# Own x and own weights loaded behind the first chunk of x, and the sample's values in four column groups

### What does this kernel compute?

```python
hn = rms_norm(x, g_pre_mix)
z, xbc, dt_raw, q, k, v = jnp.split(hn @ w_in, IN_SPLITS, axis=-1)
xbc, conv_new = causal_conv(conv_buf, xbc, conv_w, conv_b)
...
dt = jax.nn.softplus(dt_raw.astype(f32) + dt_bias.astype(f32))
...
v = v.reshape(bsz, l, ATT_HEADS, ATT_V_DIM)
v_all = jnp.concatenate([v_past.astype(dtype), v], axis=1)
```

### What does the change do?

Loads: weight 0 comes first, then both halves of the first chunk of x, weights 1 and 2 and the second chunk; the own x and the two first own weights follow them. TensorE first multiplies the matrix of ones by itself 26 times, into a bank that is overwritten later; then come the units of weights 0, 1 and 2, and the own sum and the two own weights after the second chunk's unit of weight 1. ScalarE and VectorE take their pieces in the same new order. The two first weights of the values are loaded two own weights earlier. The block with the sample rows becomes 8 float32 products of 32 rows (16 of them samples), each on the weight as loaded, spread over four groups of 32 columns of the array ("groups"), and a later product that adds the four groups ("sum"); in the first half 8 small ones for dt are added.

```diff
-        D_BANK = [6, 7] * (N_D // 2)
-
-        TM = [(n, jj, t) for jj, n in enumerate((I_VA, I_VB)) for t in (6, 7, 8, 0, 1, 2, 3, 4, 5)]
+        D_BANK = [7, 6] + [6, 7] * (N_D // 2 - 1)
+
+        OWN_PART = -1
+        x_no = {0: 1, OWN_PART: 2, 1: 3, 2: 4}
+
+        TM = [(n, jj, t) for jj, n in enumerate((I_VA, I_VB)) for t in (6, 7, "groups", 0, "sum", 1, 2, 3, 4, 5)]
+        NU = len(TM) // 2
 
         TM_S = len(TM) - 3
-        TMB = [6 + i % 2 if i < NT else (2, 5 if i < TM_S else 3)[i % 2] for i in range(len(TM))]
+        TMB = [6 + i % 2 if i < NU else (2, 5 if i < TM_S else 3)[i % 2] for i in range(len(TM))]
...
+                if n in (I_MK, I_MK + 1):
+                    sp.wait_ge(tm_mm, 3)
+                if n in (I_MK + 3, I_MK + 4):
+                    sp.wait_ge(tm_mm, NU + 3)
...
-            sp.dma_start(flat(g("XO")[:]), xo).then_inc(ld["xo"], 16)
-            direct(0)
             n = 4 * CH_PAST[0]
+            weight(0)
             sp.dma_start(flat(g("X0")[:, 0:4, :]), xT[:, 0:n]).then_inc(ld["x0a"], 16)
-            weight(0)
             sp.dma_start(flat(g("X0")[:, 4:8, :]), xT[:, n:2 * n]).then_inc(ld["x0b"], 16)
-            direct(1)
-            sp.dma_start(g("cvs")[:], sconv).then_inc(ld["state"], 16)
             weight(1)
             weight(2)
             sp.dma_start(flat(g("X1")[:]), xT[:, x_at[1]:x_at[1] + KT * CH_PAST[1]]).then_inc(ld["x1"], 16)
+            sp.dma_start(flat(g("XO")[:]), xo).then_inc(ld["xo"], 16)
+            direct(0)
+            direct(1)
+            sp.dma_start(g("cvs")[:], sconv).then_inc(ld["state"], 16)
...
+            weight(I_VA)
+            weight(I_VA + 1)
             sp.wait_ge(dp_mm, 6)
             direct(8)
             direct(9)
-            for n in range(I_VA, I_VB):
+            for n in range(I_KB, I_VB):
...
-                w, x, wait = ((wh(0), "NH", (x_hi, half + 1)), (wh(0), "NL", (x_lo, half + 1)), (wl(0), "NH", lo_no[0]))[part]
+                w, x, wait = ((wh(0), "NH", (x_hi, half + 1)), (wl(0), "NH", lo_no[0]), (wh(0), "NL", (x_lo, half + 1)))[part]
...
-            direct(0)
-            own_stat()
-            for part in range(3):
-                first_unit(0, part)
-            first_unit(1, 0)
-            direct(1)
-            first_unit(1, 1)
-            first_unit(1, 2).then_inc(pj_mm, 1)
+            for _ in range(26):
+                mm(B[7][:, 0:P], ones[:, :], ones[:, :], start=True, stop=True)
+            for half in range(2):
+                for part in range(3):
+                    m = first_unit(half, part)
+            m.then_inc(pj_mm, 1)
             proj(1, 0)
-            pe.wait_ge(x_rs, 1)
             proj(2, 0)
             proj(0, 1)
             proj(1, 1)
             stat(0)
+            own_stat()
+            direct(0)
+            pe.wait_ge(x_rs, x_no[0])
+            direct(1)
+            pe.wait_ge(x_rs, x_no[OWN_PART])
             proj(0, 2)
+            pe.wait_ge(dp_ev, 1)
+            proj(1, 2)
             stat(1)
-            pe.wait_ge(dp_ev, 2)
-            proj(1, 2)
             stat(2)
...
+            def value_groups(n, jj, out):
+
+                for k in range(KT):
+                    q = heads_row(k % 4)
+                    m = mm(out[q, 0:256], g("xs")[:, k, :], raw(n + k // 4)[:, 256 * (k % 4):256 * (k % 4) + 256], start=(k < 4), stop=(k >= 4))
+                if not jj:
+                    for k in range(KT):
+                        m = mm(out[heads_row(k % 4), 256:VC], g("xs")[:, k, :], g("wdr")[:, k, :], start=(k < 4), stop=(k >= 4))
+                m.then_inc(tm_mm, 1)
...
+            def value_sum(jj, out):
+
+                m = mm(out[0:DS, 0:256], g("sel")[:], g(f"V{jj}")[:, T_S, :], start=True, stop=True)
+                if not jj:
+                    m = mm(out[0:DS, 256:VC], g("sel")[:], g("dsum")[:], start=True, stop=True)
+                m.then_inc(tm_mm, 1)
...
-            act.wait_ge(ld["xo"], 16)
-            act_f(g("sqo")[:], g("XO")[:], ACT.Square).then_inc(x_sq, 1)
             act.wait_ge(ld["vec"], 16)
+            high(0)
             x_high(0, 0)
-            high(0)
             x_high(0, 1)
-            act.wait_ge(x_stat, 1)
-            rstd(g("rs")[:, W - CB:W], B[5][:, 0:CB], eps6, 1.0 / D, x_rs)
             high(1)
             high(2)
             x_square(0)
             x_high(1, 0)
             x_high(1, 1)
+            act.wait_ge(ld["xo"], 16)
+            act_f(g("sqo")[:], g("XO")[:], ACT.Square).then_inc(x_sq, 1)
             x_square(1)
             x_high(2, 0)
             x_high(2, 1)
             x_std(0)
+            act.wait_ge(x_stat, x_no[OWN_PART])
+            rstd(g("rs")[:, W - CB:W], B[2][:, 0:CB], eps6, 1.0 / D, x_rs)
...
+                        act_f(g("dsum")[:], B[TMB[i]][:, 256:VC], ACT.Copy)
+                    act_f(g(f"V{jj}")[:, T_S, :], B[TMB[i]][:, 0:256], ACT.Copy).then_inc(tm_ev, 1)
+                    return
...
+                    b, r = B[TMB[i]][0:DS, :], g("rtk")[0:DS, T_S:T_S + 1]
+                    if not jj:
+                        act_f(g("dts")[0:DS, SH * T_S:SH * T_S + SH, 0], b[:, 256:VC], ACT.Copy, scale=r)
+                    act_f(g(f"V{jj}")[0:DS, T_S, :], b[:, 0:256], ACT.Copy, scale=r).then_inc(tm_ev, 1)
+                    return
...
+            low(0)
+            x_low(0, 0)
+            x_low(0, 1)
+            low(1)
+            low(2)
+            tree(0)
+            x_low(1, 0)
+            x_low(1, 1)
             dve.wait_ge(ld["xo"], 16)
             for i in range(2):
                 k = slice(4 * i, 4 * i + 4)
                 TT(g("XG")[:, k, :], g("XO")[:, k, :], bc(vec[:, G_PREMIX + 4 * i:G_PREMIX + 4 * i + 4].unsqueeze(2), [P, 4, CB]),
                    ALU.mult).then_inc(o_g, 1)
-            tree(-1)
-            x_low(0, 0)
-            low(0)
-            x_low(0, 1)
-            low(1)
+            tree(OWN_PART)
+            x_low(2, 0)
+            x_low(2, 1)
             dve.wait_ge(ld["state"], 16)
-            dve.wait_ge(x_rs, 1)
-            low(2)
+            dve.wait_ge(x_rs, x_no[OWN_PART])
             conv_evac(0)
             conv_evac(1)
-            x_low(1, 0)
-            x_low(1, 1)
-            tree(0)
-            x_low(2, 0)
-            x_low(2, 1)
             tree(1)
...
+            CP(g("xs"), g("XG")[:, :, 4:36])
+            lnk(TT(g("sel")[:], ident[:, 0:DS], ident[:, 32:32 + DS], ALU.add))
+            lnk(TT(g("sel")[:], g("sel")[:], ident[:, 64:64 + DS], ALU.add))
+            TT(g("sel")[:], g("sel")[:], ident[:, 96:96 + DS], ALU.add)
```

More of the change, by code:

```diff
@@ L160, in build @@
         for name, shape in ((f"raw{RAWX}", [P, WI]), ("z", [P, 4, NO]), ("BC", [P, 4, CB]), ("xfs", [P, 4, DS]), ("cst", [P, S_END]), ("vec", [P, V_END]), ("row", [P, R_END]), ("ones", [P, P]),
-                            ("eps6", [P, 1]), ("eps5", [P, 1]), ("nlam", [P, 1]), ("lams", [P, 2]), ("rtk", [P, NT]),
+                            ("eps6", [P, 1]), ("eps5", [P, 1]), ("nlam", [P, 1]), ("lams", [P, 2]), ("sel", [P, DS]), ("dsum", [P, SH]), ("rtk", [P, NT]),
                             ("dt", [P, NT, SH]), ("ad", [P, NT, SH]), ("wdec", [P, 80]), ("adr", [P, PT_, SH]),
@@ L168, in build @@
         T["Bk"] = T["xdts"]
+        T["xs"] = T["row"][:, R_LAM:R_LAM + 256].rearrange("p (k c) -> p k c", k=KT)
         T["wdr"] = T["wdec"][:, 0:KT * SH].rearrange("p (k h) -> p k h", k=KT)
@@ L172, in build @@
         T["mR"] = sb("mR", [P, SEQ], BF16)
-        D_SLOT = [R_W, R_W + 1, 2, 3, 0, 1, 2, 3, 0, 1]
+        D_SLOT = [R_W + 2, R_W + 3, 2, 3, 0, 1, 2, 3, 0, 1]
         g = T.__getitem__
@@ L244, in used @@
             if n < I_MK:
-                return tm_mm, (NT if n < I_VB else 2 * NT)
+                return tm_mm, (NU if n < I_VB else 2 * NU)
             if n < I_D:
@@ L267, in weight_high @@
             act.wait_ge(w_raw[raw_slot(n)], 16 * raw_no[n])
-            if n == 2:
+            if n == 3:
                 act.wait_ge(dp_mm, 2)
@@ L619, in own_stat @@
             def own_stat():
-                pe.wait_ge(x_sum, 1)
-                mm(B[5][:, 0:CB], ones[:, :], g("sqo")[:, 0, :], start=True, stop=True).then_inc(x_stat, 1)
+                pe.wait_ge(x_sum, x_no[OWN_PART])
+                mm(B[2][:, 0:CB], ones[:, :], g("sqo")[:, 0, :], start=True, stop=True).then_inc(x_stat, 1)
             def first_unit(half, part):
                 o, (c0, c1) = B[pj_bank(0, 0)], CHUNKS[0]
-                w, x, wait = ((wh(0), "NH", (x_hi, half + 1)), (wh(0), "NL", (x_lo, half + 1)), (wl(0), "NH", lo_no[0]))[part]
+                w, x, wait = ((wh(0), "NH", (x_hi, half + 1)), (wl(0), "NH", lo_no[0]), (wh(0), "NL", (x_lo, half + 1)))[part]
                 pe.wait_ge(w_hi, 1)
@@ L635, in stat @@
                 w = CH_PAST[c]
[L636 to L640, removed]
+                pe.wait_ge(x_sum, x_no[c])
+                if c == 1:
+                    pe.wait_ge(dp_ev, 2)
+                if c == 2:
```

(69 more changed lines are left out.)

### What did one profiled run look like?

How to read it: one execution, slowest core, us unless ns; L and a number is a source line. 1 busy time by engine, 2 the same in 40 slices (tenths; PEclk the granted TensorE clock), 3 DMA queues, 4 the chain that set the end, 5 groups by cost and what they waited for, 6 DMA issues and landing times.

```text
span 505.0 us, 8642 instructions; the slowest of 8 cores (500.3 to 505.0 us)
## 1 busy us (share of the span) xinstructions
PE 482.8 (96%) x3667; PEld 465.8 (92%) x3667; DVE 223.5 (44%) x514; ACT 151.5 (30%) x301; POOL 50.1 (10%) x39
## 2 busy tenths in 40 slices
PE   2899999899999999999999999999999999999994
PEld 2899999899999999888879999988899999999994
DVE  2688995474670768876460114151421111111003
ACT  1886643331232203247443531222120010001001
POOL 0000000000000000104646440210020000000000
PEclk9999999999999999999999999999989999999999
DMA  7980805700410200034557390799999999991001
GB/s 203 327 257 24 277 1 167 249 2 1 184 46 1 59 27 1 26 126 127 189 170 237 122 302 11 227 323 313 308 338 335 312 329 338 334 341 47 2 1 47
DMA packets 25926, 84.99 MB, mean 168 GB/s; under 512 B 3328, under 2 KB 6432, under 8 KB 25248
## 3 DMA queue, kind: packets, MB, share of 16 engines
q1 hardware_dynamic: 25888, 84.44, 52.0%
HBM read 80.61 MB, written 3.83 MB: 167 GB/s over the span
## 4 chain that ended last, share of the span: by engine, by line
PE 88%; DMA 6%; DVE 3%; ACT 2%; issue 1%; SPq 1%; ACTq 0%
PE bank L1098 17%; PE bank L592 12%; PE bank L594 12%; PE bank L593 12%; PE bank L981 9%; PE bank L1114 9%; PE bank L616 4%; DMA X<-in_xT 2%; DMA mr<-in_memT 2%; DMA raw<-in_wall 2%; PE bank L833 2%; PE bank L854 1%; PE bank L776 1%; PE bank L666 1%; PE bank L848 1%
## 5 line engine op out<-in xcount | busy, mean ns | idle before, releaser
L592 PE MATMUL bank<-N,wh 128*128 128x348 f32 (+1 forms) x232 | 76.3, 329 | 0.0
L594 PE MATMUL bank<-N,wl 128*128 128x348 f32 (+1 forms) x232 | 74.5, 321 | 0.0
L593 PE MATMUL bank<-N,wh 128*128 128x348 f32 (+1 forms) x232 | 74.3, 320 | 0.0
L1098 PE MATMUL bank<-Y,s 128*128 128x144 f32 x560 | 68.9, 286 | 0.0
L1098 PEld LDWEIGHTS bank<-Y,s 128*128 128x128 f32 x560 | 68.7, 190 | 0.0
L981 PE MATMUL bank<-Y,s 128*128 128x144 f32 x368 | 46.3, 286 | 0.5 <-ACT Y L1452 0.5
L981 PEld LDWEIGHTS bank<-Y,s 128*128 128x128 f32 x368 | 45.7, 190 | 0.8 <-issue 0.7
L592 PEld LDWEIGHTS bank<-N,wh 128*128 128x128 f32 x232 | 43.6, 188 | 0.3
L593 PEld LDWEIGHTS bank<-N,wh 128*128 128x128 f32 x232 | 43.6, 188 | 0.2
L594 PEld LDWEIGHTS bank<-N,wl 128*128 128x128 f32 x232 | 43.6, 188 | 0.0
L592 PE MATMUL bank<-wh,N 128*128 128x264 f32 (+1 forms) x144 | 41.2, 286 | 0.0
(11 more groups left out here) (349 smaller groups left out, 834.4 us busy)
## 6 DMA issues: line engine op xcount, KB each, us to landing
s<-in_wall SPq DMA_DIRECT2D x85, 512.0 KB, 18.2
raw<-in_wall SPq DMA_DIRECT2D x45, 512.0 KB, 10.3
X<-in_xT SPq DMA_DIRECT2D x2, 696.0 KB, 11.1
X<-in_xT SPq DMA_DIRECT2D x1, 1392.0 KB, 17.1
mr<-in_memT SPq DMA_DIRECT2D x1, 1024.0 KB, 9.9
mraw<-in_memT SPq DMA_DIRECT2D x2, 512.0 KB, 4.6
out_mk<-mk SPq DMA_DIRECT2D x1, 1024.0 KB, 6.2
ck<-in_cmk SPq DMA_DIRECT2D x1, 1024.0 KB, 11.4
```

Source lines behind the costliest of these rows:

```text
L592: mm(out, ah, bh, start=(i == 0), stop=False)
L593: mm(out, ah, bl, start=False, stop=False)
L594: m = mm(out, al, bh, start=False, stop=(i == last))
L1098: m = mm(B[2 * (f % 4) + q][:, 0:NO], late(n)[:, ck(k)], Y[:, k, :], start=(k == 0), stop=(k == KT - 1))
```

### How fast was the old version?

| what | before |
|---|---|
| time, median of 3 | 506.07 us (505.57 to 562.03) |
| the profiled execution | 507.15 us, span of its slowest core 505.0 us |
| TensorE busy (PE) | 482.8 us, 96% |
| VectorE, ScalarE, GpSimd busy | 223.5, 151.5, 50.1 us |
| first of 40 slices, PE busy | 2 tenths; all others 8 or 9 |
| DMA, mean over the span | 168 GB/s; 203 GB/s in the first slice |

### What did the forecast say?

TensorE, busy for 96% of the span, was taken as the bound. Start +0.1, values' weights -1.5 and sample values -1.9 take 3.3 off 506.07, giving 502.8 us; range 499.5 to 506.0.

### Faster or slower?

Change in run time: +0.34%.

| | before | after |
|---|---|---|
| median of 8 runs each, same chips | 506.34 us | 507.84 us |
| ratio of after to before | | 1.0034, 95% interval 1.0024 to 1.0044 |
| profiled execution: time, span of its slowest core | 507.15, 505.0 us | 507.2, 505.1 us |
| spans of all 8 cores in it | 500.3 to 505.0 us | 500.3 to 505.1 us |
| TensorE busy on the slowest core | 482.8 us | 490.0 us |

The account below looks back on a forecast made before the run.

Parts of the forecast that it names:

- so the start gives about nothing: Start of the kernel: second unit 4.6 us earlier, but two own weights and own sum afterwards cost 4.7; net +0.1 us.
- other side: Slower outcome: clock falls between ones and first unit, column groups run serially, VectorE late for own evacuations; about 509 us.
- slow stretch: Start: first own weight took 4.28 us, twice the second; products of ones were expected to move this slowness into empty time.
- 3.4 us for the values part: Sample values and values' weights: 1.9 us saved by column groups plus 1.5 us by fetching two weights earlier.
- The groups' term: Sample values: column groups, sum and small dt products replace a pair of 2.9 us units, saving 0.7 + 1.2, about 1.9 us.
- The stall's term: Values' weights: fetching two earlier ends TensorE's 1.50 us wait for the turned copies behind them; 1.5 us taken off.

### Why was the prediction wrong?

The prediction was 502.8 us, with a range from 499.5 to 506.0; the kernel took 507.84 against 506.34 before. It had a gain of 3.3 us and the measured outcome is a loss of 1.5 us. The change has two parts, which runs took apart: the new start, and the values part (column groups, their sum, and two weights of the values fetched earlier).

**The main cause of the loss.** In the new order the row sum of the second chunk of x stands behind the last chunk's unit of weight 1, directly ahead of the third chunk's row sum. That one needs ScalarE's row scale of the second chunk, so TensorE sits idle for 1.26 us and then for 0.65 us more on every core. On 3 of 8 cores the granted clock then fell to 0.50 for about 3.4 us, which costs 1.7 us each. With that one line moved back the kernel took 504.56 us against 506.98 for the changed kernel and 505.35 for the one before, all on one chip. The 2.4 us fit the trace: 1.9 us of waits less the 0.35 that stays, and 1.7 us on 3 of 8 cores (0.6 in the mean), are 2.2.

**The second wait needs both parts of the change.** The 0.65 us come since VectorE takes four small operations for the column groups, 0.8 us in all, just ahead of the evacuation that TensorE needs next. With the new start alone, without those operations, no core has this wait while all have the 1.26 us. This is read from the traces; no run moved the four operations alone.

**The first step that failed: "so the start gives about nothing".** It priced the start as work moved: x earlier, two own weights and the own sum later, in sum +0.1 us. As far as it went that was near. x's first half was there at 10.5 us (estimate 10.3, though 0.6 MB less at 0.3 MB/us would be 2.0 us and give 10.7); the unit of weight 1 started at 17.6 us in the mean (estimate 18.1); and with the row sum moved back the transposes of the row scales, behind all of the start, began at 50.42 us, where the old start with the same values part had 50.39. In the time the new start with the row sum in its old place was 0.7 us better than the old start, 504.56 against 505.29. What the sum left out was that the diff also swapped a row sum and a unit. The swap adds no work, and it takes away the 3.8 us of products that hid ScalarE's scale. The prediction's other side named VectorE as late for the moved own evacuations. Its sum of the squares was not late: it was ready at 43.98 us and TensorE asked for it at 47.89. Late, by 0.65 us, was another evacuation, of the convolution's input.

**The clock.** The prediction expected the products of ones to take the slow stretch into the empty time, and named a second fall as part of the other side. Both happened: the ones took 8 to 9 us, the faster rate came at 5 to 7 us, and after a gap of 1.2 to 2.6 us the granted clock went to 0.50 inside the first unit on all 8 cores. As a cause of the loss this was priced too high: with the row sum moved back and 38 ones, and no fall at the start on any core, the kernel took 504.73 us against 504.56 with 26, as that stretch waits for x anyway. The later fall, at 48 to 56 us, did cost: in the second profile of the changed kernel the three cores with it reached the transposes 1.8 us after the others. Over all profiles it was on 8 of the 24 core records with both waits, on none of 8 with the 1.26 us alone and on none of 56 with neither of them, 24 of which had the 0.35 us. That it follows from the waits is likely by these counts, and no run isolates it.

**The second step that failed: 3.4 us for the values part** (1.9 for the sample values in column groups, 1.5 for the stall that the earlier fetch ends). Measured alone, it gave 0.06 us in the time, 505.29 against 505.35, and 0.8 us in the span averaged over the 8 cores.

*The groups' term of 1.9 us was right* (its own terms add up to 0.7 and 1.3, so 2.0). The groups ran at once, 1.07 us for 16 instructions (1.1 forecast), and with dt products and sums they took TensorE 2.0 us less than the two units that they replace, on every core. On their tiles the Trainium skill says the same, "TensorEngine Tiling (Array Packing)", in its Key Properties: different tiles can load weights and multiply in parallel. The trace agrees, since one behind the other they would be 3.4 us, an estimate: the two instructions of the sum took 0.60 us and one of them 0.38, so 0.21 lies between their starts, 16 times.

*The stall's term of 1.5 us was three times too large.* It was the wait of TensorE for the turned copies, taken from the slowest core's page and counted in full. Before, it was on 4 of 8 cores (1.2, 0.5, 1.5 and 0.8 us), about 0.5 in the mean. The mechanism was right: after the earlier load no core has it.

*The rest was given back at a wait that the kernel before did not have.* The memory's load is issued once VectorE is through with the state-space part, and VectorE did not gain as much as TensorE: on all 8 cores before, the load was issued 1.5 us ahead of the first product of the attention, and with the values part it is issued within 0.2 us of that product. In one execution of the changed kernel it landed 3.6 us after the issue on one core and 7.0 on another. ScalarE takes it ahead of squares that TensorE needs. Before, TensorE came late enough for this not to show. With the memory's parts taken behind those squares, the values part gave 2.0 us, 503.21 against 505.22, with the stretch behind it back at 75.3 us on every core. So the 3.4 us were 1.4 us too large even then, of which the stall makes 1.0.

Together, on one chip and each step against the one before it: the values part -0.1, the rest of the new start -0.7, the swapped row sum +2.4, in all +1.6 us (505.35, 505.29, 504.56, 506.98). The same steps in the mean span of the cores are -0.8, -0.9 and +2.6. The forecast was -3.4 for the values part, +0.1 for the start and nothing for the swap, so the values' term accounts for more of the miss (3.3) than the swap does (2.4), and the rest of the start was better than forecast by 0.8. Each median of the slowest core is good to some 0.9 us against the kernel before, so its -0.1 and -0.7 alone could not be told from nothing. A kernel with both the row sum and the memory's parts moved was not run.

### What carries over to other kernels?

When a diff reorders a tuned kernel, do not stop at what moves far and is large. List for each small instruction on the bottleneck engine what stands between it and the one that needs its result: here one row sum of 0.7 us that changed places with one unit cost 2.4 us. Time taken out of the bottleneck engine counts only up to the next place where another engine, paced by something else, had just been in time. So look for waits with little slack behind the change, and read a stall on all cores before it is put into the sum. Where the slowest of many cores is the metric, set the mean span of the cores beside it: it showed 0.8 us where the slowest core showed 0.06.

### What did the runs show of the hardware that was not expected?

Filling TensorE's idle start with work and then leaving a gap did not keep its clock. With 26 products of ones the granted clock fell to 0.50 in the first unit on all 8 cores in both profiles of the changed kernel, and on 4, 5 and 6 of 8 in three profiles of other kernels with the same start (the row sum ahead, twice, and the start alone), so on 31 of 40 core records; with 38, which end at the first unit, it fell before 22 us on none of 16. So the fall goes with the gap, and also with something that changes from one execution to the next: in the profile with 4 of 8 the gaps were 1.1 to 1.6 us on the cores without it and 1.3 to 3.4 us on those with it.

The first ones run at 4 to 5 instructions a microsecond up to 4 to 7 us and the later ones at 9, and the column of the granted clock shows 1.00 in both. The trace has no record of the clock for the slow stretch: its first one begins at the faster rate, to about 0.1 us (7.3 and 7.2 us on core 1). The slow first stretch, like that of the kernel before, whose first own weight (16 instructions) took 4.28 us and whose second took 2.17, is seen in the durations and not in that column.

The same two loads of 0.5 MB, the memory's, landed 3.6 us after their issue on one core and 7.0 us on another in one execution of the changed kernel (medians of the two loads), though each core issues them at the same point of the program.
